# Decode attention over paged keys and values: biases inside the score accumulation, one matmul for page offsets, pages as 64 rows of two tokens, loops unrolled

**Trace summary.** One profiled execution on the slowest core, in us unless ns is written; L12 is line 12 of the kernel. 1 busy time (PEld: TensorE's weight loads), 2 busy tenths in 40 slices (PEclk: granted clock), 3 DMA queues, 4 the chain that ended last, 5 costly groups with the idle time before them and its releaser, 6 DMA issues. The chain is left out here.

```text
span 3808.1 us, 52765 instructions
## 1 busy us (share of the span) xinstructions
PE 3488.4 (92%) x18932; PEld 2413.4 (63%) x18932; DVE 1710.7 (45%) x2708; ACT 1174.9 (31%) x1611; POOL 1196.8 (31%) x1146
## 2 busy tenths in 40 slices
PE   7999999796966999999999999999799999978998
PEld 5777777672814555656565656565367777757887
DVE  3222221251516556555655555555244353445554
ACT  4221221040314445454545454554410000000110
POOL 0000000133333566666666666666500000000000
PEclk9999999796977999999999999999899999989999
DMA  4222332399884121212121212100212111136765
GB/s 147 96 93 102 119 110 78 137 353 353 295 323 99 25 45 34 45 34 45 34 45 34 46 34 45 34 17 12 85 54 77 44 44 55 55 101 186 207 212 163
DMA packets 215996, 392.36 MB, mean 103 GB/s; under 512 B 60135, under 2 KB 102120, under 8 KB 213775
## 3 DMA queue, kind: packets, MB, share of 16 engines
q1 hardware_dynamic: 195079, 322.22, 27.2%
q0 software_dynamic: 20768, 68.17, 4.8%
HBM read 288.50 MB, written 101.99 MB: 103 GB/s over the span
## 5 line engine op out<-in xcount | busy, mean ns | idle before, releaser
L928 DVE TENSOR_REDUCE at_max_parts<-at_mx 128x1 f32<-128x512 f32 (+3 forms) x1152 | 731.4, 646 | 498.3 <-PE at_mx L997 428.9
L802 POOL TENSOR_TENSOR at_pair_sum<-at_probs 128x1024 f32<-128x1024 f32 x224 | 532.0, 2375 | 428.5 <-ACT at_probs L852 428.5
L852 ACT ACTIVATE at_probs<-at_st,at_gap 128x1024 f32<-128x1024 f32 x448 | 497.5, 1112 | 526.9 <-PE at_st L1029 525.9
L1049 PE MATMUL at_o_ps<-at_probs,at_v 128*64 128x512 f32 (+3 forms) x2304 | 544.9, 584 | 0.0
L1028 PE MATMUL at_st<-at_q_all,at_k_all 128*128 128x512 f32 (+3 forms) x1152 | 477.4, 414 | 0.0
L997 PE MATMUL at_mx<-at_k_one,at_q_top 67*128 67x512 f32 (+3 forms) x1152 | 454.0, 395 | 8.7 <-DVE at_max_parts L928 5.9
L1029 PE MATMUL at_st<-at_q_one,at_k_one 67*128 67x512 f32 (+3 forms) x1152 | 439.6, 382 | 0.0
L1028 PEld LDWEIGHTS at_st<-at_q_all,at_k_all 128*128 128x128 f32 x1152 | 218.5, 190 | 225.9 <-ACT at_probs L852 108.7
L93 PE MATMUL ga_acc<-ga_h_high,ga_w_high 128*128 128x512 f32 x768 | 312.3, 407 | 22.5 <-DVE ga_h_low L1293 21.0
L94 PE MATMUL ga_acc<-ga_h_low,ga_w_high 128*128 128x512 f32 x768 | 308.7, 402 | 0.0
L95 PE MATMUL ga_acc<-ga_h_high,ga_w_low 128*128 128x512 f32 x768 | 308.4, 402 | 0.0
(11 more groups left out here) (302 smaller groups left out, 4974.5 us busy)
## 6 DMA issues: line engine op xcount, KB each, us to landing
dc_pages<-in_cache_k_dram SPq DMA_DIRECT2D x128, 256.0 KB, 6.0
dc_pages<-in_cache_k_dram POOLq DMA_DIRECT2D x128, 256.0 KB, 5.7
dc_pages<-in_cache_v_dram SPq DMA_DIRECT2D x128, 256.0 KB, 7.1
dc_pages<-in_cache_v_dram POOLq DMA_DIRECT2D x128, 256.0 KB, 5.7
pj_x<-in_x_prompt_dram SPq DMA_DIRECT2D x32, 512.0 KB, 3.7
scratch_h_t<-pj_h_t SPq DMA_DIRECT2D x8, 2048.0 KB, 9.9
at_q_raw<-scratch_q_t SPq DMA_DIRECT2D x128, 128.0 KB, 3.0
at_k_raw<-scratch_k_t SPq DMA_DIRECT2D x64, 256.0 KB, 4.1
```

The source lines that it names most:

```text
L802: chain.link(nc.gpsimd.tensor_tensor(pair, first, second, ALU.add))
L852: nc.scalar.activation(probs[:, s % RING], st[:, s % 2], ACT.Exp, bias=bias).then_inc(exp_done, 1)
L928: nc.vector.tensor_reduce(max_parts[:, b % AHEAD, t, c:c + 1], mx[:, bank_of["unit", k] % 2, 0:width], AX_X, ALU.max).then_inc(bank_done, 1)
L1049: last = nc.tensor.matmul(o_ps[half * HD:(half + 1) * HD, b % 2, at:TILE], v[:, h % 2, 4 * c + own], probs[:, s % RING, half, at:TILE], st ...
```

**Timings so far.**

| | us |
|---|---|
| median of 3 runs | 3806.81 |
| lowest, highest | 3802.3, 3811.97 |
| profiled execution | 3809.71 |
| its span | 3808.1 |
| busy: TensorE | 3488.4 (92%) |
| busy: VectorE | 1710.7 (45%) |
| busy: ScalarE | 1174.9 (31%) |
| busy: GpSimd | 1196.8 (31%) |

**Computes.**

```python
k_past = cache_k[l][page_table].reshape(b_s, past, N_HEADS, HEAD_DIM)
v_past = cache_v[l][page_table].reshape(b_s, past, N_HEADS, HEAD_DIM)
f_past = cache_logf[l][page_table].reshape(b_s, past, N_HEADS)
k_all = jnp.concatenate([k_past.astype(k.dtype), k], axis=1)
v_all = jnp.concatenate([v_past.astype(v.dtype), v], axis=1)
F = jnp.cumsum(jnp.concatenate([f_past.astype(jnp.float32), logf], axis=1), axis=1)
...
s = jnp.einsum('bqhd,bkhd->bhqk', q, k, preferred_element_type=jnp.float32) * ATTN_SCALE
s = s + (jnp.transpose(fq, (0, 2, 1))[..., :, None] - jnp.transpose(fk, (0, 2, 1))[..., None, :])
...
p = jax.nn.softmax(s, axis=-1)
return jnp.einsum('bhqk,bkhd->bqhd', p.astype(v.dtype), v)
```

**Change tried.** The biases of a page are no longer built ahead of the keys. Two matmuls at the head of each step's score accumulation put the sums over later tokens of a page into PSUM; VectorE adds the offset of the later pages as a scalar when it copies the scores out, and takes the maximum of each step's scores. The offsets of all pages come from one matmul of page sums, which VectorE reduces from the gathered forget logs. The forget logs of the second half are turned and summed among the values of the first half. A page is loaded as 64 rows of two tokens (4 KB), so that a pair of pages of a sequence fills 64 partitions each; the order of tokens in scores and probabilities follows (even tokens of both pages, then odd ones). The scores of the new tokens come after the keys. All loops over steps are unrolled. GpSimd issues its first loads ahead of most of its masks.

```diff
+        def k_step(half, st):
+            return half * 2 * STEPS + st
+
+        def v_step(half, st):
+            return (half * 2 + 1) * STEPS + st
+
+        def load_step(eng, sequences, loaded, n):
+
+            half, kind, st = n // (2 * STEPS), n // STEPS % 2, n % STEPS
+            cache = (io["cache_k"], io["cache_v"])[kind]
+            rows = cache[0].rearrange("n (i e) h d -> i n (e h d)", e=2)
+            if n >= RING:
+                eng.wait_ge(page_free[n % RING], n // RING)
+            for b in sequences:
+                for g in range(PG):
+                    at = (half * HB + b) * NPAGE + st * PG + g
+                    page = eng.value_load(table[0:1, at:at + 1], min_val=0, max_val=cache.shape[1] - 1)
+                    eng.dma_start(pages[g * HP:(g + 1) * HP, n % RING, b].rearrange("p e w -> p (e w)"),
+                                  rows[:, bass.ds(page, 1)].rearrange("i n c -> i (n c)")).then_inc(loaded[n % RING], 16)
+
+        def wait_pages(eng, n):
+            for loaded in (page_loaded_sp, page_loaded_pool):
+                eng.wait_ge(loaded[n % RING], (n // RING + 1) * LOADED)
...
+            for n in range(2):
+                load_step(pool, range(HB // 2, HB), page_loaded_pool, n)
...
+            nc.vector.tensor_reduce(in_block[:], ident[:].rearrange("p (b g) -> p b g", b=HB), AX_X, ALU.add).then_inc(lf_chain, 1)
+
+            def lf_copy(half):
+
+                dve.wait_ge(lf_turned, half + 1)
+                lf = kt[:, 2:4].rearrange("p a (h b g) -> p (a h) b g", h=CH, b=HB)
+                for b in range(HB):
+                    rows = lf_rows[:].rearrange("p g (b h q) -> p b g h q", b=HB, h=H)[:, b]
+                    last = nc.vector.tensor_copy(rows, lf[:, :, b].rearrange("p h g -> p g h").unsqueeze(3).to_broadcast([P, NPAGE, H, DS]))
+                last.then_inc(lf_ready, 1)
+
+            def lf_sums(half, n):
+
+                dve.wait_ge(lf_gathered, 32)
+                if half:
+                    dve.wait_ge(after_done, half)
+                nc.vector.tensor_reduce(lf_total[:], lf_pages[:, half].rearrange("p (t h) -> p h t", h=H), AX_X, ALU.add).then_inc(lf_chain, 1)
+                dve.wait_ge(lf_chain, n + 1)
+                nc.vector.tensor_tensor(lf_spread[:].rearrange("p (b h q) -> p b h q", b=HB, h=H),
+                                        lf_total[:].unsqueeze(1).unsqueeze(3).to_broadcast([P, HB, H, DS]),
+                                        in_block[:].unsqueeze(2).unsqueeze(3).to_broadcast([P, HB, H, DS]), ALU.mult).then_inc(spread_ready, 1)
+
+            def copy_after(half):
+                dve.wait_ge(after_done, half + 1)
+                nc.vector.tensor_copy(after[:].rearrange("p g s -> p (g s)"), after_ps).then_inc(after_ready, 1)
...
+            dve.wait_ge(later_built, 1)
+            dve.wait_ge(lf_chain, 1)
+            nc.vector.tensor_tensor(later_parts[:], later[:].rearrange("p g (b s) -> p g b s", b=HB),
+                                    in_block[:].unsqueeze(1).unsqueeze(3).to_broadcast([P, PG, HB, STEPS]), ALU.mult).then_inc(lf_chain, 1)
+            dve.wait_ge(lf_chain, 2)
+            nc.vector.tensor_reduce(later_page[:], later_parts[:].rearrange("p g b s -> p g s b"), AX_X, ALU.add).then_inc(lf_chain, 1)
...
+            lf_sums(0, 3)
+            lf_copy(0)
+            copy_after(0)
...
+                def evac_kt(st):
+                    g = half * STEPS + st
+                    if g >= 2:
+                        dve.wait_ge(sc_done, g - 1)
+                    for b in range(HB):
+                        dve.wait_ge(kt_done, g * 8 + 2 * b + 2)
+                        nc.vector.tensor_copy(k_t[:, g % 2, b, 2:4].rearrange("p c t -> p (c t)"), kt[:, (2 * b + 1) % 4]).then_inc(kt_evac_dve, 1)
+                    nc.vector.nop().then_inc(page_free[k_step(half, st) % RING], 1)
+
+                def evac_scores(st):
+                    g = half * STEPS + st
+                    dve.wait_ge(sc_done, g + 1)
+                    cols = s[:, st * STEP:(st + 1) * STEP]
+                    out = cols.rearrange("p (e g i) -> p e g i", e=2, g=PG)
+                    new = sc[:, g % 2, 0:STEP].rearrange("p (e g i) -> p e g i", e=2, g=PG)
+                    for page in range(PG):
+                        last = nc.vector.tensor_scalar(out[:, :, page], new[:, :, page], after[:, page, st:st + 1], None, ALU.add)
+                        last.then_inc(sc_evac, 1)
+                    dve.wait_ge(sc_evac, (g + 1) * PG)
+                    nc.vector.tensor_reduce(max_parts[:, st:st + 1], cols, AX_X, ALU.max).then_inc(max_chain, 1)
+
+                evac_kt(0)
+                for st in range(1, STEPS):
+                    evac_kt(st)
+                    evac_scores(st - 1)
+                evac_scores(STEPS - 1)
...
+                nc.vector.tensor_copy(s[:, PAST:], new_ps).then_inc(new_evac, 1)
+                nc.vector.tensor_reduce(max_parts[:, STEPS:], new_ps, AX_X, ALU.max).then_inc(max_chain, 1)
+                dve.wait_ge(new_evac, half + 1)
+                dve.wait_ge(max_chain, (half + 1) * (STEPS + 1))
+                nc.vector.tensor_reduce(shift[:], max_parts[:], AX_X, ALU.max, negate=True).then_inc(shift_ready, 1)
...
+                    if half == 0 and st == LF_TURN_AFTER + 1:
+                        lf_sums(1, 4)
+                        lf_copy(1)
+                    if half == 0 and st == LF_SUM_AFTER + 1:
+                        copy_after(1)
...
+            def turn_lf(half):
+                pe.wait_ge(lf_gathered, 32)
+                if half:
+                    pe.wait_ge(kt_evac_act, half * STEPS * HB)
+                    pe.wait_ge(kt_evac_dve, half * STEPS * HB)
+                by_head = lf_pages[:, half].rearrange("p (t h) -> p t h", h=H)
+                for h in range(H):
+                    last = nc.tensor.transpose(kt[:, 2 + h // 4, h % 4 * P:(h % 4 + 1) * P], by_head[:, :, h], ident[:])
+                last.then_inc(lf_turned, 1)
+
+            def sum_after(half):
+                pe.wait_ge(lf_chain, 3)
+                pe.wait_ge(spread_ready, half + 1)
+                if half:
+                    pe.wait_ge(after_ready, half)
+                nc.tensor.matmul(after_ps, lf_spread[:], later_page[:].rearrange("p g s -> p (g s)"), start=True, stop=True).then_inc(after_done, 1)
+
+            def turn(half, st):
+                g = half * STEPS + st
+                n = k_step(half, st)
+                wait_pages(pe, n)
+                for b in range(HB):
+                    for pair, evac in enumerate((kt_evac_act, kt_evac_dve)):
+                        if g * HB + b >= 2:
+                            pe.wait_ge(evac, g * HB + b - 1)
+                        bank = kt[:, (2 * b + pair) % 4].rearrange("p (c t) -> p c t", c=2)
+                        for c in range(2):
+                            for e in range(2):
+                                chunk = 2 * pair + c
+                                last = nc.tensor.transpose(bank[:, c, e * P:(e + 1) * P], pages[:, n % RING, b, e, chunk * P:(chunk + 1) * P], ident[:])
+                        last.then_inc(kt_done, 1)
+
+            def score(half, st):
+                g = half * STEPS + st
+                if g >= 2:
+                    pe.wait_ge(sc_evac, (g - 1) * PG)
+                out = sc[:, g % 2, 0:STEP].rearrange("p (e g i) -> p e g i", e=2, g=PG)
+                for page in range(PG):
+                    nc.tensor.matmul(out[:, :, page], lf_rows[:, st * PG + page], later[:], start=(page == 0), stop=False)
+                pe.wait_ge(kt_evac_act, (g + 1) * HB)
+                pe.wait_ge(kt_evac_dve, (g + 1) * HB)
+                for c in range(CH):
+                    for b in range(HB):
+                        last = nc.tensor.matmul(sc[b * 32:(b + 1) * 32, g % 2, 0:STEP], q_blocks[:, half * HB + b, c], k_t[:, g % 2, b, c],
+                                                start=False, stop=(c == CH - 1))
+                last.then_inc(sc_done, 1)
+
+            def turn_probs(half, st):
+                g = half * STEPS + st
+                pe.wait_ge(exp_done, g + 1)
+                if g >= 2:
+                    pe.wait_ge(pt_copied, g - 1)
+                for e in range(2):
+                    last = nc.tensor.transpose(kt[:, g % 2, e * R:(e + 1) * R], probs[:, g % RING, e * P:(e + 1) * P], ident[:])
+                last.then_inc(pt_done, 1)
+
+            def weigh(half, st):
+                g = half * STEPS + st
+                n = v_step(half, st)
+                pe.wait_ge(pt_copied, g + 1)
+                wait_pages(pe, n)
+                for e in range(2):
+                    for b in range(HB):
+                        last = nc.tensor.matmul(o[b * 32:(b + 1) * 32], probs_t[:, g % 2, e, b * 32:(b + 1) * 32], pages[:, n % RING, b, e],
+                                                start=False, stop=(st == STEPS - 1 and e == 1))
```

(207 more changed lines are left out.)

31 lines of the change are left out of this document (14 added, 17 removed).

**Outcome.** Slower: a run takes 1.3% more time than it did.

The kernel became slower by 1.3%: 3856.84 us median of four runs (3844.07 to 3868.52) against 3806.24 us before, a ratio of 1.0131 with a 95% interval of 1.0091 to 1.0171. The profiled execution, the slowest of the four, took 3868.52 us, 59 us more than that of before. All of this lies in decode: the copy of its last result starts at 1206.0 us of the span, where it started at 1144.5 us before, while TensorE's first work of decode starts at 720.4 us, where it started at 720.5 us.

The account below looks back on a forecast made before the run. Decode was taken as nearly level between TensorE and the DMA engines, with most to gain where neither moves pages. Terms: -48 - 5 - 7 + 16 + 4 = -40 us, about 3767 us, range 3742 to 3835 us.

Parts of the forecast that it names:

- a term of zero: Decode's page loads: rows of two tokens were given no gain, since no row of the profile prices them.
- The stretches of page sums and biases: Ahead of decode's second half, TensorE's 13.81 us of sums and 9.94 us of biases leave the path: 48 us saved.
- the wait behind the spreading of the forget logs: TensorE's 4.71 us wait for the second half's forget logs moves under the values: 5 us saved.
- The biases inside the steps of keys: Bias matmuls return inside the keys' steps, where TensorE has no slack: 8 us per half, 16 us added.
- Taking the maximum by parts: Maximum over all scores, 4.45 us per half, is taken per step: 3.5 us gone, twice, 7 us saved.
- moving the new tokens' scores behind the keys: New tokens' scores, now after the keys in decode: 4 us in all allowed as added time.
- The way to end slower: Decode's 64-partition loads meet in one half; 387 GB/s falls to 300, pages take 447 us, not 347; slower 0.26.
- the rival: The slower ending, by loads meeting in the same half of the partitions: kernel near 3850 us; slower 0.26.

**Why the prediction was wrong.**

The forecast was 3767 us, 40 us faster; the change measured 3856.84 us, 51 us slower.

**The main cause.** The forecast gave the new page layout, two tokens to a row of 64 partitions, a term of zero, because no row of the profile priced it. That step failed. Each page load now writes partitions 0 to 63 or 64 to 127 alone, and the transfers of decode run at 279 to 304 GB/s with the DMA engines full, where in the kernel before they ran at 384 to 388 when full. The DMA share then stands at 1.03 to 1.04 from 740 to 1180 us, and decode lasts as long as its 134 MB of pages take. With that layout alone put back to 128 rows of one token the kernel took 3765.32 us, so the term is about 92 us (3856.84 - 3765.32), more than twice the 40 us that the other terms came to. With the 64 rows of 4 KB kept, but laid on every second partition instead of on 64 neighbours, it took 3765.85 us, and its values moved at 417 GB/s: it is the choice of partitions, not the number of rows or their size.

The order of the loads matters too. The pages are loaded by two queues, those of SyncE and GpSimd, and in the changed kernel each alternates between the lower and the upper half of the partitions, at 279 to 304 GB/s. With only the order changed, so that both queues load the lower half first and then the upper, the kernel took 3928.98 us at 233 to 282 GB/s; with each queue kept to a half of its own it took 3820.5 us at 309 to 336 GB/s. With the order of the changed kernel and every second partition it took 3765.85 us, at 417 to 418 GB/s among the values. What in the hardware makes the choice of partitions matter is not seen in any trace here.

**The rest of the sum came out, in part by luck.** With the layout put back the kernel was 43 us below the 3808.39 us of the kernel before beside it, where the terms gave -40. The errors of single terms cancelled:

- The stretches of page sums and biases, with the wait behind the spreading of the forget logs, were forecast at 48 and 5 us and were worth 49: the keys of the first four sequences began at 739.7 us instead of 759.6, and those of the second four 3.3 us after the last values of the first, instead of 32.5.
- The biases inside the steps of keys were forecast at 16 us. They cost TensorE 0.61 us in each step (two pages of each of four sequences), 19.7 us in all; the two stretches of keys became 21.5 us longer together (from 87.0 us each to 97.4 and 98.1). A step of keys then took 5.96 us, and TensorE set it.
- Taking the maximum by parts and moving the new tokens' scores behind the keys was forecast to gain 3 us net. The pause between the last scores of the pages and the first work on values fell from 6.5 to 2.8 us, twice, which is 7.5 us.
- The values were not in the sum. Their 128-row loads ran at 408 to 411 GB/s in this kernel against 387 to 388 before, and the two stretches of values took 7 us less.

**The way to end slower was named, and priced too low in chance.** The forecast had it that loads of the same half meet, the rate falls to 300 GB/s, and the kernel ends near 3850 us. The resource was the right one, and the time was met to within 7 us. That closeness is partly luck: the 300 GB/s came from no row, no working led to 3850 (the forecast of 3767 plus the 100 us that the pages were to take longer would be 3867), and loads of the two queues that meet could explain only a part, since queues that kept to different halves of the partitions still moved only 309 to 336 GB/s. What was wrong was to hold the gain as the likelier case, and to end the range at 3835, below the rival's own time: a term that no row prices, on the resource that bounds the stage, was entered as zero instead of as an open one.

**What to carry to other kernels.**

Where transfers bound a stage, look at which partitions each single transfer writes before counting any saving beside it. Here pages packed as two tokens to a partition moved at 417 to 418 GB/s among the values when they interleaved (one page on the even, one on the odd partitions), and at 279 to 304, about a quarter below the 387 of the kernel before, when each filled a half of the partitions. Read GB/s beside the DMA share: where the DMA engines were full, the share stood at 1.02 to 1.06, and the rate anywhere from 233 to 418 GB/s.

**What the runs showed of the hardware.**

- Keeping the two queues on opposite halves of the partitions does not make up for the layout: the rate stayed at 309 to 336 GB/s, against 417 among the values for the same pieces on every second partition. Whether the rest is lost inside a transfer to one half or between transfers was not taken apart further.
- On 64 partitions of one half, loads of 2 KB pieces moved at 240 to 264 GB/s and loads of 4 KB pieces at 279 to 304. Among the values, spread over all partitions, 128 rows of 2 KB moved at 408 to 411 and 64 rows of 4 KB at 417 to 418.
- The same loads of 128 rows of 2 KB among the values moved at 387 to 388 GB/s in the kernel before and at 408 to 411 with the rest of the change, with a DMA share of 1.04 in both. No run isolates why; it stays open.
